# Order of the 512 column and 256 column matmuls in the feed-forward up units of a two-block fp32 kernel

**Profile.** How to read it: one execution, slowest core, us unless ns; L and a number is a source line. 1 busy time by engine, 2 the same in 40 slices (tenths; PEclk the granted TensorE clock), 3 DMA queues, 4 the chain that set the end, 5 groups by cost and what they waited for, 6 DMA issues and landing times.

```text
span 1685.1 us, 24000 instructions
## 1 busy us (share of the span) xinstructions
PE 1613.9 (96%) x9768; PEld 1422.7 (84%) x9768; DVE 1154.3 (69%) x1492; ACT 822.2 (49%) x972; POOL 51.8 (3%) x41
## 2 busy tenths in 40 slices
PE   5899698899999999999999999999999999999998
PEld 4786688888887888898999888888888999988886
DVE  6778996869788766665457766666666555666665
ACT  6454224556555544455335544454445643454443
POOL 1000100000000000001000000000000020000000
PEclk9898899999999999999999999999999999999999
DMA  5422223355545455544345555545554534555552
GB/s 226 175 75 100 101 101 125 125 205 200 200 175 200 179 199 182 190 177 173 117 160 198 181 199 183 191 155 210 185 197 153 200 126 157 173 186 211 186 195 80
DMA packets 39813, 284.48 MB, mean 169 GB/s; under 512 B 4512, under 2 KB 4768, under 8 KB 5920
## 3 DMA queue, kind: packets, MB, share of 16 engines
q1 hardware_dynamic: 38864, 279.00, 45.7%
q10 hardware_dynamic: 848, 4.02, 0.6%
HBM read 281.96 MB, written 1.05 MB: 168 GB/s over the span
## 4 chain that ended last, share of the span: by engine, by line
PE 81%; DVE 13%; ACT 3%; issue 2%; POOL 0%; DMA 0%; POOLq 0%; ACTq 0%; DVEq 0%
PE pairs L754 18%; PE pairs L755 9%; PE pairs L580 8%; PE pairs L581 7%; PE pairs L582 7%; PE big L580 7%; PE big L581 7%; PE big L582 7%; DVE wlo L523 4%; DVE ar L1619 3%; PE pairs L758 3%; PE pairs L768 1%; PE pairs L757 1%; ACT whi L517 1%; DVE ar L1627 1%
## 5 line engine op out<-in xcount | busy, mean ns | idle before, releaser
L523 DVE TENSOR_TENSOR wlo<-raw,whi 128x2048 fp32r<-128x2048 f32 x260 | 595.4, 2298 | 260.5 <-ACT whi L517 257.7
L517 ACT ACTIVATE whi<-raw 128x2048 fp32r<-128x2048 f32 x260 | 494.1, 1910 | 83.9 <-PE big L582 70.9
L754 PE MATMUL pairs<-h_both,whi 128*128 128x512 f32 x1400 | 502.3, 398 | 2.4 <-DVE ar L1619 2.4
L755 PE MATMUL pairs<-h_both,wlo 128*128 128x256 f32 x1400 | 392.8, 281 | 0.0
L754 PEld LDWEIGHTS pairs<-h_both,whi 128*128 128x128 f32 x1400 | 263.4, 188 | 59.9 <-issue 2.0
L755 PEld LDWEIGHTS pairs<-h_both,wlo 128*128 128x128 f32 x1400 | 264.4, 189 | 8.3
L580 PE MATMUL pairs<-h_both,whi 128*128 128x256 f32 x808 | 233.1, 288 | 0.0
L581 PE MATMUL pairs<-h_both,whi 128*128 128x256 f32 x808 | 230.0, 285 | 0.0
L582 PE MATMUL pairs<-h_both,wlo 128*128 128x256 f32 x808 | 229.7, 284 | 0.0
L1207 ACT ACTIVATE ar<-pairs 128x512 f32<-128x512 f32 x136 | 81.0, 597 | 302.6 <-PE pairs L758 230.4
L580 PE MATMUL big<-whi,b_hi 128*128 128x512 f32 x454 | 179.0, 394 | 2.5 <-DVE wlo L523 1.3
(11 more groups left out here) (243 smaller groups left out, 2099.2 us busy)
## 6 DMA issues: line engine op xcount, KB each, us to landing
raw<-weights SPq DMA_DIRECT2D x263, 1024.0 KB, 4.8
ar<-consts ACTq DMA_DIRECT2D x1, 2112.0 KB, 10.9
ar<-mem ACTq DMA_DIRECT2D x1, 1024.0 KB, 6.7
x_rows<-x SPq DMA_DIRECT2D x1, 1024.0 KB, 10.3
out<-ar SPq DMA_DIRECT2D x2, 512.0 KB, 2.6
c<-consts SPq DMA_DIRECT2D x1, 568.5 KB, 4.5
ar<-ssm_bc SPq DMA_DIRECT2D x1, 512.0 KB, 14.9
ar<-g_final ACTq DMA_DIRECT2D x1, 512.0 KB, 3.5
```

The source lines that it names most:

```text
L517: act.activation(whi[:, slot(u), :], raw[:, u % RING, :], ACT.Copy).then_inc(S("hi_done"), 1)
L523: dve.tensor_tensor(wlo[:, slot(u), :], raw[:, u % RING, :], whi[:, slot(u), :].bitcast(F32), ALU.subtract)\
L754: pe.matmul(out, hi, both, start=kk == 0, stop=False)
L755: pe.matmul(out[:, 0:TOK], lo, h_hi[:, kk, :], start=False, stop=False)
```

**Starting point.**

- time, median of 3 runs: 1680.56 us (1680.45 to 1683.45)
- the profiled execution: its time, its span: 1686.88 us, 1685.1 us
- TensorE (PE) busy: 1613.9 us, 96% of the span
- TensorE weight loads (PEld) busy: 1422.7 us, 84%
- VectorE (DVE) busy: 1154.3 us, 69%
- ScalarE (ACT) busy: 822.2 us, 49%
- DMA, mean: 169 GB/s
- mean granted TensorE clock: 0.984 of full speed
- chain of waits, by engine: PE 81%, DVE 13%, ACT 3%, issue 2%

**Reference program.**

```python
def swiglu_half(h, w1, w3, w2):
    return 0.5 * ((jax.nn.silu(h @ w1) * (h @ w3)) @ w2)

def first_block(...):
    ...
        h2 = rmsnorm(x, norm_ffn_g[i])
        up = causal_dwconv(h2 @ w_up[i], conv_w[i], conv_b[i])
        g_ff, v_ff = up[..., :D_FF], up[..., D_FF:]
        x = x + (jax.nn.silu(g_ff) * v_ff) @ w_down[i]

def second_block(...):
    for l in range(DEPTH_2):
        x = x + swiglu_half(rmsnorm_2(x, g_ffn1[l]), w1_ffn1[l], w3_ffn1[l], w2_ffn1[l])
        ...   # attention, retention, pooling, gates, output product
        x = x + swiglu_half(rmsnorm_2(x, g_ffn2[l]), w1_ffn2[l], w3_ffn2[l], w2_ffn2[l])
    return rmsnorm_2(x, g_final)
```

**Modification.** In each half of an up unit the sixteen matmuls are the same as before, on the same tiles and into the same bank. Before, a 512 column matmul and a 256 column one took turns, with the last two exchanged. After, seven 512 column matmuls run first, then the eight of 256 columns, then the eighth of 512 columns. The waits ahead of a unit and the signal on its last matmul are as they were.

```diff
                     for half in range(2):
                         out = pairs[:, 2 * par + half, :]
+                        def both(kk):
+                            return pe.matmul(out, w(k, l, (half * KD + kk) * P, P)[0],
+                                             h_both[:, kk, :, :].rearrange("p a t -> p (a t)"),
+                                             start=kk == 0, stop=kk == KD - 1)
+
+                        for kk in range(KD - 1):
+                            both(kk)
                         for kk in range(KD):
-                            hi, lo = w(k, l, (half * KD + kk) * P, P)
-                            both = h_both[:, kk, :, :].rearrange("p a t -> p (a t)")
-                            if kk < KD - 1:
-                                pe.matmul(out, hi, both, start=kk == 0, stop=False)
-                                pe.matmul(out[:, 0:TOK], lo, h_hi[:, kk, :], start=False, stop=False)
-                            else:
-                                pe.matmul(out[:, 0:TOK], lo, h_hi[:, kk, :], start=False, stop=False)
-                                last = pe.matmul(out, hi, both, start=False, stop=True)
+                            pe.matmul(out[:, 0:TOK], w(k, l, (half * KD + kk) * P, P)[1], h_hi[:, kk, :],
+                                      start=False, stop=False)
+                        last = both(KD - 1)
                     fin(last)
```

**Effect.** Change in run time: -0.3%.

The changed kernel takes 1680.09 us (median of 20 runs, 1675.43 to 1682.03), the kernel before, in the 20 runs of this comparison, 1684.8 us (1680.45 to 1687.06). The ratio is 0.997 with a 95% interval of 0.9963 to 0.9976, a gain of about 5 us. The three earlier runs of the kernel before are among these 20; their median, 1680.56 us, lay 4.2 us under the median of all 20. In the profiled executions TensorE's mean granted clock was 0.93 of full speed in the first 367 us, ahead of the first up unit that the change touches, and 1.00 behind that, in both kernels.

The account below looks back on a forecast made before the run. TensorE was taken to bound the kernel where the change acts. 200 halves at 0.04 us less make 8 us, counted as 7 us after some loss, from 1680.56 to 1673.5 us; range 1669 to 1680 us.

Parts of the forecast that it names:

- TensorE bound the up units and nothing else move: Up units: TensorE's four lines there make 31% of the chain of waits; no other engine gets or loses work.
- 0.227 and 0.120 us as the pitches of uniform rows: Up-unit matmuls: wide following wide was put at 0.227 us, narrow in a row of 32 at 0.120 us.
- a half of 2.77 us at best: One half of an up unit: eight wide and eight narrow matmuls at uniform pitches, 8 x 0.347 = 2.77 us.
- one surplus of 6 ns: Each half in the new order: one width change in and out stays, some 6 ns, giving 2.78 us.
- 46 ns for the half before: Alternating half of an up unit: about 0.046 us longer than its parts, some 6 ns per pair, from width changes.
- the 8 us of the sum before its deduction: All 200 halves of the up units: 0.04 us less each, which makes 8 us.
- took off 1 us: Up units: nearer waits for VectorE or ScalarE, and starts read to 0.01 us, cut the 8 us to 7 us.
- the base: Whole kernel before the change: 1680.56 us, the median of three earlier runs, from which the forecast gain was taken.
- strongest way to the other side: Narrow run in each half: weight loads no longer hidden, 0.01 us more per matmul, 16 us added, 1697 us.

**Why the prediction was right in its direction and wrong in its number.**

An up unit is two halves, each of eight wide matmuls (512 columns) and eight narrow ones (256 columns); the change orders each of the 200 halves anew. The pitch is the time from the start of one matmul to the start of the next.

**What caused the measured gain.** In the order before, a wide matmul follows a narrow one nearly every time, and most of the eight wide matmuls of a half then have a pitch of 233 to 241 ns instead of the 227 ns of a row of wide ones. In the new order only the first wide ones after the narrow run pay, and the rest have 227 ns. All pitches of the up units together fell by 5.6 us, from 567.3 to 561.7 us; the span of the profiled execution fell by 5.0 us, and the ratio of 0.997 (0.9963 to 0.9976) says 5 us. With every matmul of the old order made 512 columns wide, all pitches were 227 ns, so neither the alternation of high and low weights nor a shared activation tile or bank costs anything by itself: it takes a change of width. A change of width is not enough, though: in another order the two widths alternated at 0.347 us for a pair, as quick as uniform rows, as told at the end of this part.

**The prediction had TensorE bound the up units and nothing else move.** Right. The idle time ahead of the wide matmuls stayed 2.4 us, and VectorE and ScalarE were as busy as before (1154.1 and 822.3 us).

**It took 0.227 and 0.120 us as the pitches of uniform rows, and so a half of 2.77 us at best.** Right. Behind a down unit, where the matmuls before it are all wide, a half takes 2.772 us in the changed kernel, and the narrow ones in their run have 113, 119 and then 120 ns.

**It let one surplus of 6 ns stay in each half of the new order.** This is the term of the sum that was mis-sized, at 17 to 19 ns measured. The prediction took 46 ns for the half before and divided it by its pairs, as if each change of width had a fixed price. Measured, the return from a narrow run to wide matmuls costs 25 ns over the next five (233, 236, 228, 232, 231 ns, then 227), of which the first two narrow ones (113 and 119 ns for 120) give back 8. With one narrow run of sixteen for a whole unit the five pitches were the same. A kernel that alternates is back at a narrow one before the five are through, which is how I read its smaller price for each pair; no run shows that by itself. In the 155 halves behind another half the surplus of the new order is 17 to 19 ns (25 - 8, or 2.793 - 2.774 us), not 6. The 45 others, behind down units for the most part, show none in themselves, but of the five dear pitches of a half ahead of a down unit four fall into that down unit, whose first four pitches grew by 13 ns in all. By medians the gain within the halves is (155 x 28 + 45 x 41) / 200 = 31 ns each, 6.2 us in all, against the 8 us of the sum before its deduction.

**It took off 1 us because waits for VectorE or ScalarE would come nearer.** About as much was lost, but little of it to waits. The 11 pitches of the up units that hold a wait (over 0.3 us each) grew by 0.08 us in all, from 6.31 to 6.39. The first four of these halves in each of the five feed-forward blocks gained 0.22 us over all five blocks, where four halves elsewhere gained about 0.12 us each time, which would be 0.6 us; all 11 waits lie there, and the kernel before ran some of these halves with pitches of 230 and 117 ns, without a surplus, so that they had less to gain. And the 0.6 us by which the fall of the pitches of the up units, 5.6 us, exceeds that of the span, 5.0 us, is the 13 ns in each of the 45 stretches behind up units. So the size of the deduction was met by luck.

**The predicted time.** 1673.5 us was forecast, in a range of 1669 to 1680, and 1680.09 us measured, 6.6 us more. Of these, 2.3 us are the gain, forecast at 7 us and measured at about 5 (0.3% and not 0.4%), and 4.2 us are the base: the forecast started from 1680.56 us, the median of three runs, and the 20 runs of the kernel before have a median of 1684.8 us and go from 1680.45 to 1687.06 us. The base was taken as exact. As a ratio the forecast range, 0.993 to 0.9997, holds 0.997.

The spread of the base goes with the granted clock. Of 46 executions of the kernel before that were timed beside the experiments, the five with a mean granted clock of 0.988 took 1680.31 to 1680.70 us, a range that holds the base of the forecast, and the 23 with 0.984 took 1683.16 to 1686.95 us. The execution from whose trace the pitches were read had 0.984 and took 1686.88 us. At one clock the gain stands clear: at 0.983, seven executions of the changed kernel took 1680.15 to 1682.03 us and four of the kernel before 1684.93 to 1687.12 us.

**Its strongest way to the other side was that a run of narrow matmuls would lay bare the weight loads and cost 10 ns more for each.** It did not: 120 ns in the run of eight, and 120 ns in a run of sixteen.

The Trainium skill, in "TensorE: Matmul & The Clock Gate", section "Back-to-back issue gap", gives the isolated gap of warm matmuls as their columns over 2.4 GHz and 2.5 ns more, an estimate of 216 ns for 512 columns and 109 ns for 256. That is for a single matmul; the traces have streams, with a weight load for each matmul, at 227 and 120 ns and a granted clock of 1.00, and the measurement decides. The ratio of the two orders comes from neither figure, since both orders have the same matmuls.

**What stays open.** What holds the five matmuls after a narrow run up was not found. The pitches depend on more than the order of widths: with the two halves of a unit mixed so that wide and narrow ones alternate in two PSUM banks, the same unit took 5.639 us behind a down unit and 5.554 us as the next one behind that, and the two lengths took turns where four units stood in a row. The shorter is within 6 ns of what uniform rows would take (2 x 2.774 = 5.548 us). An alternation shifted by one wide matmul, in one bank, showed both rhythms too, 0.353 and 0.347 us for a pair. With two narrow runs in each half, the halves behind another half took 2.805 and 2.788 us in turn. Such differences repeat place by place, so they are not noise: the time of a group of matmuls depends on what ran ahead of it. So alternation is not slow as such; the kernel before happens to sit in the slower rhythm in nearly all of its halves. What sets the rhythm was not tried, nor widths that alternate on high weights alone.

**What to carry to other kernels.**

Where TensorE is bound by its own pitch, compare the pitch of mixed matmuls with the pitches of uniform rows in the same trace, place by place: that shows a few nanoseconds for each matmul that busy shares hide. Grouping matmuls of one width gives them back in part, and fewer and longer groups give more (all pitches of the up units make 560.2 us with one group for a whole unit and 561.7 us with one for each half, though the ratios of 0.9963 and 0.997 to the kernel before have overlapping intervals), but count the cost of coming back to wide ones once for each group, look for it also in the matmuls behind the part that was changed, and expect tenths of a per cent. For a change of this size, forecast a ratio, give the base the spread of its own runs, and compare executions of the same mean granted clock.

**What the runs showed of the hardware.**

- At a granted clock of 1.00 a row of 512 column matmuls, each with its own weight load, has a pitch of 227 ns, and a row of 256 column ones 120 ns; a narrow one right after a wide row took 113 ns.
- After a narrow run of eight or sixteen the next five wide pitches were 233, 236, 228, 232 and 231 ns, and then 227, also where the later ones belong to another product (the down unit) with other tiles.
- Alternation of the two widths (W wide, N narrow, pitches in ns) ran for the most part in one of two rhythms: three pairs of W233 N117, W241 N120 and W236 N113 (0.353 us a pair), or two of W231 N113 and W232 N118 (0.347 us a pair). The same instructions ran in the slower one behind a down unit and in the quicker one in the up unit behind that; of four such units in a row the first and third took 5.639 us, the second and fourth 5.554 us.
- The time of the kernel before went with the mean granted clock: 1680.31 to 1680.70 us in five executions at 0.988, 1683.16 to 1686.95 us in 23 at 0.984.
